# A decoder step on 8 cores: page gathers held to four in flight, token norms by square root and reciprocal

## The chip, the cores and the metric

One Trainium2 chip, all 8 cores of it, one program per core. The time of an execution is that of the slowest core, in device microseconds; the time of a kernel is the median of its runs. Cores 0 to 3 lie on one die, cores 4 to 7 on the other.

## The reference

One step of a hybrid decoder layer, for a prompt of 512 tokens and for 8 samples of one token each, with the same weights (model width 2048). Cut to what matters:

```python
h = rmsnorm(x, norm_mix_g);  pin = h @ w_in              # one projection for two head groups
y_r = rwkv7(pin[..., :RWKV_PROJ])                        # 16 recurrent heads of 64 channels
y_d = diff_attention(q, k, v)                            # 8 heads; a sample also reads 2048 past keys/values
#   k_past = cache_k[page_table], v_past = cache_v[page_table]       16 pages of 128 tokens a sample
x = x + concat(y_r, y_d) @ w_o
x = x + cross_attend(rmsnorm(x, norm_cross_g), mem_k, mem_v, w_cq, w_co)     # 4 heads, 256 memory tokens
hf = rmsnorm(x, norm_ffn_g)
x = x + (silu(hf @ w_gate) * (hf @ w_up)) @ w_down       # 5632 hidden columns
y = rmsnorm(x, final_norm_g)
# rmsnorm(x, g) = x * rsqrt(mean(x * x) + 1e-6) * g
```

## The kernel before

Each core takes 64 rows of the prompt and one sample token (65 rows, `NTOK`), and computes what its rows need of the prompt ahead of them. Matrix products in float32 are made of three products of a rounded part (`hi`, written by ACT, L227) and a remainder (`lo`, by DVE, L231), so every 1 MB block of weights passes DMA, ACT, DVE and PE in that order.

The program has four stages, each a block of its own with one hand-written instruction stream per engine: the input projection with the prompt's attention (to about 500 us), the preparation of the recurrent heads together with the sample's attention over its pages (L686 to L867, about 500 to 581 us), the scan over eight chunks, and the post stage (from L1398, about 770 us to the end), which streams 212 blocks of weights through eleven slots on SP's DMA queue: memory keys and values, `w_o`, `w_cq`, `w_co`, gate and up, down.

In the preparation stage POOL gathers 16 pages of keys and then 16 pages of values by indirect DMA, 512 KB each, into a ring of 16 slots (L694 to L700). A key page waits for nothing. A value page n waits until the scores of the round that read its slot are done (`sp0` for n = 16 to 23, `sp1` for 24 to 31, L696). Behind the sixteenth gather POOL clears `page_weights` (L702). PE meanwhile makes 48 small products (`items`, L722), in the order n, w, a for each of eight column tiles j, through five PSUM banks: a bank is written again once DVE (n, L836) or ACT (w and a, L785) has read it. All of them count in one semaphore of PE, `P`. After the items of j = 3 PE waits for key pages 0 to 7 and makes their scores (L716, `sp0`), after j = 6 for pages 8 to 15 (`sp1`). Softmax, the combination of the maps (L751) and the products with the value pages (L761, which wait for the value pages four by four) follow.

In the post stage the tokens are normalised three times. `rms(n)` on ACT (L1456): wait for the new rows `x`, square all 2048 columns with a running sum (L1459), wait for DVE's mean square (`mean_square`, L1588), then Ln (L1461) and Exp with scale -0.5 (L1463), which gives the reciprocal root `rs(n)`. Norm 1 stands in the middle of the `mv` blocks, norm 2 between `w_co` and the gate and up blocks, norm 3 at the end, where DVE multiplies the rows by `rs(3)` and the gains in two halves (L1717), and SP stores each half when it is done (L1441). Cross attention has its own Exp between norms 1 and 2 (L1498), the FFN a Sigmoid between norms 2 and 3 (L1533).

Of the kernel before, what the change touches and what calls it, by code (L numbers as in the profile page):

```python
# [16 lines left out]
D = 2048  # L17
# [3 lines left out]
PAGES = PAST // PAGE  # L21
# [24 lines left out]
FFC = D_FF // 512  # L46
# [28 lines left out]
ALU = mybir.AluOpType  # L75
# [162 lines left out]
def decoder_kernel(nc, w, vec, con, mask, xt, xtok, g_fin, memt, kc, vc, mkc, mvc, s0, pages, w2a2, g2,  # L238
                   kv_o, y_o, wkv_p, wkv_s, shift, mk_o, mv_o):
    with ExitStack() as stack:  # L240
        def sem(name):
            return stack.enter_context(nc.semaphore(name))
# [18 lines left out]
        def C(name):  # L261
            return cn[:, CON[name][0]:CON[name][1]]
# [420 lines left out]
                   + ["ws", "ov", "unit", "rates", "o4", "ys"])  # L683
        ws_zeroed = sem("page_weights_zeroed")

        with nc.Block() as block:  # L686
            @block.sync
            def _(sp):
# [2 lines left out]
            @block.gpsimd  # L691
            def _(pool):
                pool.wait_ge(outs, n_outs[0])
                for n in range(2 * PAGES):  # L694
                    if n >= SLOTS:
                        pool.wait_ge(P.sem, P.at(f"sp{(n - SLOTS) // 8}"))  # L696
                    rows = kcr if n < PAGES else vcr
                    pool.indirect_dma_start(out=ring[:, n % SLOTS, :], out_offset=None, in_=rows,
                                            in_offset=bass.IndirectOffsetOnAxis(ap=ids[:, n % PAGES:n % PAGES + 1], axis=0))\
                        .then_inc(page_in[n % SLOTS], 16)  # L700
                    if n == SLOTS - 1:
                        pool.memset(ws[:, :, :], 0.0).then_inc(ws_zeroed, 1)  # L702

            @block.tensor
            def _(pe):
                def page_wait(n):
                    pe.wait_ge(page_in[n % SLOTS], 16 * (n // SLOTS + 1))

                def page_scores(r):

                    for n in range(8 * r, 8 * r + 8):
                        page_wait(n)
                    for h in range(HEADS):
                        for g in G4:
                            at = 8 * r + 2 * g
                            mm = pe.matmul(ps[32 * g:32 * g + 16, r, 0:2 * PAGE].rearrange("p (a b) -> p a b", a=2), qz[:, h, :],  # L716
                                           ring[:, at:at + 2, h * 128:h * 128 + 128], start=(h == 0), stop=(h == HEADS - 1),
                                           tile_position=(0, 32 * g))
                    mm.then_inc(P.next(f"sp{r}"), 1)
# [34 lines left out]
                pe.wait_ge(V_.sem, V_.at("ws"))  # L754
                for m in range(PAGES // 4):
                    for g in G4:
                        page_wait(PAGES + 4 * m + g)
                    for half in range(2):
                        for g in G4:
                            n = 4 * m + g  # L760
                            mm = pe.matmul(ps[32 * g:32 * g + 32, half, :], ws[:, n, :], ring[:, n, half * 512:half * 512 + 512],  # L761
                                           start=(m == 0), stop=(m == PAGES // 4 - 1), tile_position=(0, 32 * g))
# [595 lines left out]
        def eight(b):  # L1358
# [13 lines left out]
        AF = Steps(sem("post_act"), ["yh"] + [f"h1_{b}" for b in B4] + ["sq1", "ln1", "rt1"] + [f"qt{b}" for b in B4]  # L1372
                   + [f"e{h}" for h in range(XH)] + ["pt0", "ov0", "ov1", "pt1", "oh0", "ov2", "oh1", "ov3", "oh2", "oh3"]
                   + [f"h2_{b}" for b in B4] + ["sq2", "ln2", "rt2"] + [y for n in range(FFC) for y in (f"sg{n}", f"hh{n}")]
                   + ["sq3", "ln3", "rt3"])
        VF = Steps(sem("post_dve"), ["yl"] + [f"x1_{b}" for b in B4] + [y for b in B4 for y in (f"g1_{b}", f"l1_{b}")] + ["ms1"]
                   + [f"q{b}" for b in B4] + [f"{y}{m}" for z in (("max", "neg"), ("inv", "w")) for m in range(2) for y in z] + [f"ol{h}" for h in range(XH)]
                   + [f"x2_{b}" for b in B4] + [y for b in B4 for y in (f"g2_{b}", f"l2_{b}")] + ["ms2"]
                   + [y for n in range(FFC) for y in (f"z{n}", f"h{n}", f"hl{n}")] + [f"x3_{b}" for b in B4] + ["ms3", "y0", "y1"])
# [18 lines left out]
        with nc.Block() as block:  # L1398
            @block.sync
            def _(sp):  # L1400
# [36 lines left out]
                        sp.wait_ge(outs, n_outs[0])  # L1437
                        sp.dma_start(gfin[T, :], g_fin.to_broadcast([NTOK, D])).then_inc(gf_in, 16)
                for s in range(2):
                    sp.wait_ge(VF.sem, VF.at(f"y{s}"))  # L1440
                    store(sp, y_o[:, 1024 * s:1024 * s + 1024], x[T, 1024 * s:1024 * s + 1024])  # L1441
                sp.wait_ge(state_out, 48)
                sp.wait_ge(outs, n_outs[0])
# [2 lines left out]
            def _(act):  # L1446
# [5 lines left out]
                def split_hi(n, b):  # L1452
                    act.wait_ge(VF.sem, VF.at(f"g{n}_{b}"))
                    act.activation(four(ah, b), four(tmp, b), ACT.Copy).then_inc(AF.next(f"h{n}_{b}"), 1)  # L1454

                def rms(n, to):  # L1456

                    act.wait_ge(VF.sem, VF.at(f"x{n}_3"))
                    act.activation(to, x[T, :], ACT.Square, accum_out=ss(n)).then_inc(AF.next(f"sq{n}"), 1)  # L1459
                    act.wait_ge(VF.sem, VF.at(f"ms{n}"))  # L1460
                    act.activation(rs(n), rs(n), ACT.Ln).then_inc(AF.next(f"ln{n}"), 1)  # L1461
                    act.wait_ge(AF.sem, AF.at(f"ln{n}"))
                    act.activation(rs(n), rs(n), ACT.Exp, scale=-0.5).then_inc(AF.next(f"rt{n}"), 1)  # L1463
# [63 lines left out]
                for n in range(FFC):  # L1527
                    for i in range(FF + 8 * n + (4 if n else 2), FF + 8 * n + 10):
                        W.hi(act, i)
                    act.wait_ge(W.used, FF + 8 * n + 8)  # L1530
                    if n >= 2:
                        act.wait_ge(VF.sem, VF.at(f"z{n - 2}"))
                    act.activation(sg[T, n % 2, :], ps[T, 2 * (n % 2), :], ACT.Sigmoid, scale=rs(2)).then_inc(AF.next(f"sg{n}"), 1)  # L1533
                    for i in range(FF + 8 * n + 10, FF + 8 * n + 12):
                        W.hi(act, i)
                    act.wait_ge(PF.sem, PF.at(f"ht{n}"))
                    act.activation(four(hh, n), quad(4 + n % 2), ACT.Copy).then_inc(AF.next(f"hh{n}"), 1)
                for i in range(DN + 4, NALL):
                    W.hi(act, i)
                rms(3, q_tok[T, :])  # L1540

            @block.vector
            def _(dve):
# [4 lines left out]
                def step(ins, name):  # L1548
                    ins.then_inc(VF.next(name), 1)
# [21 lines left out]
                def add_to_x(n, blocks_used):  # L1571
                    dve.wait_ge(W.used, blocks_used)
                    for b in B4:
                        cs = slice(512 * b, 512 * b + 512)
                        step(dve.tensor_tensor(x[T, cs], ps[T, OUT[n][b], :], x[T, cs], ALU.add), f"x{n}_{b}")
# [8 lines left out]
                        step(dve.tensor_tensor(four(al, b), four(tmp, b), four(ah, b).bitcast(f32), ALU.subtract), f"l{n}_{b}")  # L1584

                def mean_square(n):
                    dve.wait_ge(AF.sem, AF.at(f"sq{n}"))
                    step(dve.tensor_scalar(rs(n), ss(n), 1.0 / D, 1e-6, ALU.mult, ALU.add), f"ms{n}")  # L1588

                mixed(dve.memset(y_r[:, :, CH:OWN], 0.0), "zy")  # L1590
                mixed(dve.memset(yf[:, HEADS:, OWN - 1:OWN], 0.0), "zd")
# [80 lines left out]
                dve.wait_ge(AF.sem, AF.at("rt1"))  # L1672
# [22 lines left out]
                for n in range(FFC):  # L1695
                    for i in range(FF + 8 * n + (4 if n else 2), FF + 8 * n + 10):
                        W.lo(dve, i)
                    u = n % 2
                    dve.wait_ge(AF.sem, AF.at(f"sg{n}"))
                    dve.wait_ge(AF.sem, AF.at("rt2"))  # L1700
                    did(dve.scalar_tensor_tensor(sg[T, u, :], ps[T, 2 * u, :], rs(2), sg[T, u, :], ALU.mult, ALU.mult), f"z{n}")
                    if n >= 2:
                        dve.wait_ge(PF.sem, PF.at(f"ht{n - 2}"))
                    step(dve.scalar_tensor_tensor(hz[T, u, :], ps[T, 2 * u + 1, :], rs(2), sg[T, u, :], ALU.mult, ALU.mult), f"h{n}")
                    for i in range(FF + 8 * n + 10, FF + 8 * n + 12):
                        W.lo(dve, i)
                    dve.wait_ge(AF.sem, AF.at(f"hh{n}"))
                    step(dve.tensor_tensor(four(hl, n), quad(4 + u), four(hh, n).bitcast(f32), ALU.subtract), f"hl{n}")
                for i in range(DN + 4, NALL):
                    W.lo(dve, i)  # L1710
                add_to_x(3, NALL)
                mean_square(3)
                dve.wait_ge(AF.sem, AF.at("rt3"))
                dve.wait_ge(gf_in, 16)
                for s in range(2):
                    cs = slice(1024 * s, 1024 * s + 1024)
                    step(dve.scalar_tensor_tensor(x[T, cs], x[T, cs], rs(3), gfin[T, cs], ALU.mult, ALU.mult), f"y{s}")  # L1717

            @block.tensor
            def _(pe):  # L1720
# [308 lines left out]
```

## Time and profile before

| | |
|---|---|
| time, median of the runs | 1562.91 us (lowest 1562.72) |
| profiled execution, its own time | 1571.03 us |
| its span on the slowest core (core 0) | 1569.2 us |
| spans of the eight cores | 1546.9 to 1569.2 us |
| PE / DVE / ACT / POOL busy on core 0 | 92% / 60% / 46% / 7% |
| read from HBM by core 0 | 305.42 MB, 198 GB/s over the span |

The profiled execution took 1571.03 us, 1.83 us more than its span, and 8.1 us more than the median of the runs without a profile. Times in the rows are microseconds from the start of the span of that core. A busy share is an average over stages with different limits, so each stage is read by itself.

### The profile page before, as it was taken

How to read it: one execution, taken by the hardware profiler on the slowest of the kernel's cores; microseconds unless marked ns; L12 is line 12 of the kernel's file. 1: busy time of each engine (PE TensorE's matmuls, PEld its weight loads, DVE VectorE, ACT ScalarE, POOL GpSimd, SP SyncE). 2: the span in 40 equal slices, each digit the busy share in tenths (PEclk: the TensorE clock that was granted, in tenths of full speed). 3: DMA queues.
4: the chain of work that ended last, by engine and by line, in shares of the span. 5: the costliest groups of instructions: out<-in, count | busy, mean ns of one | idle time of the engine just before them, and what ended most of it. 6: DMA issues, size and time to landing. Idle time of an engine off the chain costs nothing.

```text
span 1569.2 us, 26861 instructions; the slowest of 8 cores (1546.9 to 1569.2 us)
## 1 busy us (share of the span) xinstructions
PE 1445.4 (92%) x11928; PEld 1114.0 (71%) x11928; DVE 946.0 (60%) x1027; ACT 724.7 (46%) x690; POOL 103.7 (7%) x110
## 2 busy tenths in 40 slices
PE   5899999999998859999899999998989999999996
PEld 4789999999998438888798877764545545554543
DVE  4533432354544557777685656564778878777775
ACT  5432222222221445555464445354576666666664
POOL 0100000000000522324100000000000000000000
PEclk9899999899999769999899999999999999999998
DMA  8144122533231850000278686689999999999992
GB/s 253 69 162 154 68 75 81 121 122 134 108 135 38 284 172 28 3 4 3 69 253 284 246 273 227 211 293 302 318 342 339 336 337 341 336 337 339 340 336 103
DMA packets 52971, 312.97 MB, mean 199 GB/s; under 512 B 7268, under 2 KB 11508, under 8 KB 18678
## 3 DMA queue, kind: packets, MB, share of 16 engines
q1 hardware_dynamic: 48216, 294.47, 55.6%
q0 software_dynamic: 4640, 16.79, 3.2%
q8 instruction: 94, 1.54, 0.4%
q14 instruction: 21, 0.17, 0.0%
HBM read 305.42 MB, written 5.81 MB: 198 GB/s over the span
## 4 chain that ended last, share of the span: by engine, by line
PE 29%; DMA 16%; DVE 3%; ACT 3%; issue 1%; DVEq 0%; ACTq 0%
DMA post_raw<-w 16%; PE ps L1726 9%; PE ps L1916 7%; PE ps L1789 6%; PE ps L1804 5%; DVE post_low L231 2%; ACT post_high L227 1%; PE ps L1874 0%; PE ps L1857 0%; ACT q_tokens L1459 0%; PE ps L1749 0%; ACT L1461 0%; ACT act_hi L1454 0%; PE ps L1825 0%; DVE q_tokens L1674 0%
## 5 line engine op out<-in xcount | busy, mean ns | idle before, releaser
L231 DVE TENSOR_TENSOR post_low<-post_raw,post_high 128x2048 fp32r<-128x2048 f32 x212 | 482.5, 2289 | 131.8 <-ACT post_high L227 131.2
L227 ACT ACTIVATE post_high<-post_raw 128x2048 fp32r<-128x2048 f32 x212 | 404.5, 1916 | 272.6 <-DMA post_raw<-w 159.2
L644 PE MATMUL ps<-h_hi,in_high 128*128 128x256 f32 (+2 forms) x1072 | 220.9, 286 | 16.5 <-DVE h_lo L519 15.5
L231 DVE TENSOR_TENSOR in_low<-in_raw,in_high 128x2048 fp32r<-128x2048 f32 x50 | 114.5, 2292 | 196.4 <-ACT in_high L227 196.4
L644 PE MATMUL ps<-h_hi,in_low 128*128 128x256 f32 (+2 forms) x1072 | 221.3, 287 | 0.0
L644 PE MATMUL ps<-h_lo,in_high 128*128 128x256 f32 (+2 forms) x1072 | 219.8, 286 | 0.0
L227 ACT ACTIVATE in_high<-in_raw 128x2048 fp32r<-128x2048 f32 x50 | 95.7, 1916 | 262.4 <-DMA in_raw<-w 262.4
L644 PEld LDWEIGHTS ps<-h_hi,in_high 128*128 128x128 f32 x1072 | 171.1, 193 | 19.2 <-DVE in_low L231 17.0
L644 PEld LDWEIGHTS ps<-h_hi,in_low 128*128 128x128 f32 x1072 | 168.7, 193 | 6.5 <-issue 6.5
L644 PEld LDWEIGHTS ps<-h_lo,in_high 128*128 128x128 f32 x1072 | 169.0, 193 | 0.0
L1916 PE MATMUL ps<-post_high,act_hi 128*65 128x512 f32 x352 | 99.1, 403 | 17.6 <-DVE post_low L231 13.7
L1916 PE MATMUL ps<-post_high,act_lo 128*65 128x512 f32 x352 | 97.1, 398 | 0.0
L1179 PE MATMUL ps<-inverse 64*64 64x64 f32 x2560 | 92.3, 222 | 4.6 <-ACT inverse L989 2.2
L1916 PE MATMUL ps<-post_low,act_hi 128*65 128x512 f32 x352 | 96.3, 395 | 0.0
L1179 PEld LDWEIGHTS ps<-inverse 64*64 64x64 f32 x2560 | 82.2, 135 | 14.0 <-ACT inverse L989 6.3
L1916 PEld LDWEIGHTS ps<-post_high,act_hi 128*65 128x65 f32 x352 | 43.6, 137 | 62.5 <-DVE post_low L231 26.8
L1789 PE MATMUL ps<-mem_hi,post_high 128*128 128x256 f32 x256 | 73.3, 286 | 0.0
L1916 PEld LDWEIGHTS ps<-post_high,act_lo 128*65 128x65 f32 x352 | 48.3, 137 | 34.4 <-issue 1.2
L1789 PE MATMUL ps<-mem_lo,post_high 128*128 128x256 f32 x256 | 72.7, 284 | 0.0
L1789 PE MATMUL ps<-mem_hi,post_low 128*128 128x256 f32 x256 | 72.5, 283 | 0.0
L1916 PEld LDWEIGHTS ps<-post_low,act_hi 128*65 128x65 f32 x352 | 48.1, 137 | 34.2 <-issue 1.0
L1726 PE MATMUL ps<-post_high,hidden_hi 128*65 128x512 f32 x176 | 49.5, 403 | 8.5 <-DVE post_low L231 7.9
(313 smaller groups left out, 1958.7 us busy)
## 6 DMA issues: line engine op xcount, KB each, us to landing
post_raw<-w SPq DMA_DIRECT2D x212, 1024.0 KB, 24.9
in_raw<-w SPq DMA_DIRECT2D x50, 1024.0 KB, 4.9
k_v_lora<-xt SPq DMA_DIRECT2D x4, 1028.0 KB, 16.5
mem<-memt SPq DMA_DIRECT2D x1, 2048.0 KB, 10.0
mk_o<-mem_keys SPq DMA_DIRECT2D x1, 2048.0 KB
cached_mem_keys<-mkc SPq DMA_DIRECT2D x1, 2048.0 KB, 15.6
cached_mem_values<-mvc SPq DMA_DIRECT2D x1, 2048.0 KB, 22.6
mv_o<-mem_values SPq DMA_DIRECT2D x1, 2048.0 KB
```

Of the source, the lines that this page charges most:

```text
L227: act.activation(self.hi_of(i), self.raw_of(i), ACT.Copy).then_inc(self.hi_done, 1)
L231: dve.tensor_tensor(self.lo_of(i), self.raw_of(i), self.hi_of(i).bitcast(f32), ALU.subtract).then_inc(self.lo_done, 1)
L644: mm = pe.matmul(ps[:, 2 * (turn[i] % 2) + s, 0:m], wt[:, k * 128:k * 128 + 128], at[:, k, a:a + m], start=(n == 0), stop=(n == len(steps) ...
L1179: mm = pe.matmul(ps[rows, 4 * q + b, n * CH:n * CH + CH], sl[rows, left, j, :], sl[rows, right, j, :], start=True, stop=True)
L1726: mm = pe.matmul(ps[T, banks[n], :], at[:, k, 0:NTOK], wt[:, n * 512:n * 512 + 512], start=(first and y == 0), stop=(last_ and y == 2))
L1789: mm = pe.matmul(ps[:, mem_bank("mk", n), 0:MEM], wt[:, k * 128:k * 128 + 128], mem[:, k, :], start=(k == 0 and y == 0), stop=(k == KT - 1 ...
L1804: mm = pe.matmul(ps[:, mem_bank("mv", n // 4) + m, :], mem[:, 4 * (n % 4) + k, m * 128:m * 128 + 128], wt[:, k * 512:k * 512 + 512], start ...
L1916: mm = pe.matmul(ps[T, 2 * (n % 2) + c // 4, :], at[:, c % 4 * 4 + k, 0:NTOK], wt[:, k * 512:k * 512 + 512], start=(c % 4 == 0 and y == 0 ...
```

## The change

Three things are changed.

1. Page gathers: from the fifth gather on, POOL waits, ahead of gather n, until page n - 4 has landed.
2. The reciprocal root of norms 1, 2 and 3: ACT takes the square root (Sqrt) and DVE then the reciprocal (`pw`), in place of Ln and Exp on ACT. A Sqrt of a constant column (`root_set`) stands ahead of the wait for the mean square.
3. Norm 3: ACT squares four column groups of 512, each as soon as DVE has added it; DVE multiplies the upper half of the gains by the upper half of the rows (`xg`) and then adds the four partial sums; the scaled result's lower half comes from DVE (`y0`), its upper half from ACT (`y1`).

```diff
+        IN_FLIGHT = 4
+
+        def page_landed(eng, n):
+            eng.wait_ge(page_in[n % SLOTS], 16 * (n // SLOTS + 1))
...
                 for n in range(2 * PAGES):
                     if n >= SLOTS:
                         pool.wait_ge(P.sem, P.at(f"sp{(n - SLOTS) // 8}"))
+                    if n >= IN_FLIGHT:
+                        page_landed(pool, n - IN_FLIGHT)
                     rows = kcr if n < PAGES else vcr
                     pool.indirect_dma_start(out=ring[:, n % SLOTS, :], out_offset=None, in_=rows,
...
                 for s in range(2):
-                    sp.wait_ge(VF.sem, VF.at(f"y{s}"))
+                    sp.wait_ge(*[(VF.sem, VF.at("y0")), (AF.sem, AF.at("y1"))][s])
                     store(sp, y_o[:, 1024 * s:1024 * s + 1024], x[T, 1024 * s:1024 * s + 1024])
...
+                def root_set(n):
+
+                    act.activation(scol[T, 1, 4:5], C("ones")[T, 0:1], ACT.Sqrt).then_inc(AF.next(f"ws{n}"), 1)
+
+                def root(n):
+                    if n < 3:
+                        root_set(n)
+                    act.wait_ge(VF.sem, VF.at(f"ms{n}"))
+                    act.activation(rs(n), rs(n), ACT.Sqrt).then_inc(AF.next(f"rt{n}"), 1)
+
                 def rms(n, to):
 
                     act.wait_ge(VF.sem, VF.at(f"x{n}_3"))
                     act.activation(to, x[T, :], ACT.Square, accum_out=ss(n)).then_inc(AF.next(f"sq{n}"), 1)
-                    act.wait_ge(VF.sem, VF.at(f"ms{n}"))
-                    act.activation(rs(n), rs(n), ACT.Ln).then_inc(AF.next(f"ln{n}"), 1)
-                    act.wait_ge(AF.sem, AF.at(f"ln{n}"))
-                    act.activation(rs(n), rs(n), ACT.Exp, scale=-0.5).then_inc(AF.next(f"rt{n}"), 1)
+                    root(n)
...
-                rms(3, q_tok[T, :])
+                root_set(3)
+                for b in B4:
+                    cs = slice(512 * b, 512 * b + 512)
+                    act.wait_ge(VF.sem, VF.at(f"x3_{b}"))
+                    act.activation(q_tok[T, cs], x[T, cs], ACT.Square, accum_out=scol[T, 0, 4 + b:5 + b]).then_inc(AF.next(f"sq3_{b}"), 1)
+                root(3)
+                act.wait_ge(VF.sem, VF.at("pw3"))
+                act.activation(x[T, 1024:], gfin[T, 1024:], ACT.Copy, scale=rs(3)).then_inc(AF.next("y1"), 1)
...
                 def mean_square(n):
-                    dve.wait_ge(AF.sem, AF.at(f"sq{n}"))
-                    step(dve.tensor_scalar(rs(n), ss(n), 1.0 / D, 1e-6, ALU.mult, ALU.add), f"ms{n}")
+                    if n < 3:
+                        dve.wait_ge(AF.sem, AF.at(f"sq{n}"))
+                    else:
+                        dve.wait_ge(AF.sem, AF.at("sq3_3"))
+                        did(dve.reduce_sum(ss(3), scol[T, 0, 4:8], AX.X), "ss3")
+                    did(dve.tensor_scalar(rs(n), ss(n), 1.0 / D, 1e-6, ALU.mult, ALU.add), f"ms{n}")
+                    dve.wait_ge(AF.sem, AF.at(f"rt{n}"))
+                    did(dve.reciprocal(rs(n), rs(n)), f"pw{n}")
...
                 add_to_x(3, NALL)
+                dve.wait_ge(gf_in, 16)
+                dve.wait_ge(VF.sem, VF.at("x3_3"))
+                step(dve.tensor_tensor(gfin[T, 1024:], x[T, 1024:], gfin[T, 1024:], ALU.mult), "xg")
                 mean_square(3)
-                dve.wait_ge(AF.sem, AF.at("rt3"))
-                dve.wait_ge(gf_in, 16)
-                for s in range(2):
-                    cs = slice(1024 * s, 1024 * s + 1024)
-                    step(dve.scalar_tensor_tensor(x[T, cs], x[T, cs], rs(3), gfin[T, cs], ALU.mult, ALU.mult), f"y{s}")
+                step(dve.scalar_tensor_tensor(x[T, 0:1024], x[T, 0:1024], rs(3), gfin[T, 0:1024], ALU.mult, ALU.mult), "y0")
```

Left out: the names of the new steps in the semaphore lists, PE's waits for pages under their new name, a wait of ACT for `pw2` ahead of the first Sigmoid, and two waits of DVE that the reciprocal on the same engine replaces.

## Rows read from the trace of the kernel before

**Rows 1.** Page: chain that ended last, by line, share of the span.
```profile
DMA post_raw<-w 16%; PE ps L1726 9%; PE ps L1916 7%; PE ps L1789 6%; PE ps L1804 5%; DVE post_low L231 2%; ACT post_high L227 1%; PE ps L1874 0%; PE ps L1857 0%; ACT q_tokens L1459 0%; PE ps L1749 0%; ACT L1461 0%; ACT act_hi L1454 0%; PE ps L1825 0%; DVE q_tokens L1674 0%
```

**Rows 2.** Spans by core: us, mean granted TensorE clock.
```profile
core 4: 1557.7 us, clock 0.969
```

**Rows 3.** Core 0: L698 (ns min/median/max, first, last), then timeline (start, us).
```profile
L698 POOL DMA_INDIRECT page_ring<-kc,page_rows x16: 933/937/1117, 506.2 to 525.4; - x16
...
510.38 1.13 PE L733 MATMUL ps<-kk_sq,cn 128*128 128x258 f32 x4
...
513.25 0.43 DVE L836 TENSOR_SCALAR kk_norm<-ps 128x258 f32<-128x258 f32 x1 [4.36 <-PE ps L738]
...
531.67 4.59 PE L716 MATMUL ps<-page_ring,sample_q 128*16 128x256 f32 x64
```

**Rows 4.** Core 3, timeline of the same stretch (in brackets: idle before, releaser).
```profile
497.15 1.01 POOL L698 DMA_INDIRECT page_ring<-kc,page_rows  x1 [450.72 <-SPq L686]
...
502.15 2.04 PE L733 MATMUL ps<-kk_sq,cn 128*128 128x258 f32 x4
...
516.98 0.43 DVE L836 TENSOR_SCALAR kk_norm<-ps 128x258 f32<-128x258 f32 x1 [16.44 <-remote]
...
528.07 3.65 PE L716 MATMUL ps<-page_ring,sample_q 128*16 128x256 f32 x64
```

**Rows 5.** Core 4, timeline of the same stretch.
```profile
503.18 1.02 POOL L698 DMA_INDIRECT page_ring<-kc,page_rows  x1 [455.89 <-SPq L686]
...
521.58 4.97 PE L716 MATMUL ps<-page_ring,sample_q 128*16 128x256 f32 x64 [5.48 <-DMA page_ring<-kc,page_rows]
```

**Rows 6.** Core 0: value gathers, landing of L698's gathers, first product with value pages.
```profile
L698 POOL DMA_INDIRECT page_ring<-vc,page_rows x16: 934/938/1893, 536.6 to 558.6; - x16
...
DMA to landing us min/median/max: 7.9/8.5/9.1
...
568.06 8.60 PE L761 MATMUL ps<-page_ring,page_weights 128*32 128x512 f32 x64
```

**Rows 7.** Core 0 by stretch (last: PEclk, DMA share, GB/s); a DMA issue row.
```profile
520.00:525.00 5.00, 3.96 (x8) 1.67 (x6) 3.06 (x5) 0.48 (x1) 3.89 (x4) 0.50 1.01 325
...
in_raw<-w SPq DMA_DIRECT2D x50, 1024.0 KB, 4.9
```

**Rows 8.** Core 0, timeline of the end.
```profile
1555.61 2.48 DVE L1575 TENSOR_TENSOR x_tokens<-ps,x_tokens 65x512 f32<-65x512 f32 x4 [4.59 <-PE ps L1726]
1558.12 1.91 ACT L1459 ACTIVATE q_tokens<-x_tokens 65x2048 f32<-65x2048 f32 x1 [9.43 <-DVE x_tokens L1575]
1559.94 0.19 ACT L1459 ACTIVATION_READ_ACCUMULATOR q_tokens<-x_tokens 65x1 f32 x1
1560.14 1.28 ACT L1461 ACT_TABLE_LOAD   x1
1560.16 0.15 DVE L1588 TENSOR_SCALAR token_cols<-token_cols 65x1 f32<-65x1 f32 x1 [2.07 <-ACT q_tokens L1459]
1561.44 0.20 ACT L1461 ACTIVATE token_cols<-token_cols 65x1 f32<-65x1 f32 x1
1561.66 1.28 ACT L1463 ACT_TABLE_LOAD   x1
...
1563.19 2.48 DVE L1717 SCALAR_TENSOR_TENSOR x_tokens<-x_tokens,token_cols,g_final 65x1024 f32<-65x1024 f32 x2 [2.88 <-ACT token_cols L1463]
1564.50 1.53 SPq L277 DMA_DIRECT2D y_o<-x_tokens  x2
```

**Rows 9.** Core 0, timeline around norm 1.
```profile
965.48 7.31 ACT L227 ACTIVATE post_high<-post_raw 128x2048 fp32r<-128x2048 f32 x4
...
969.75 0.73 PE L1804 MATMUL ps<-post_high,mem_hi 128*128 128x512 f32 x2 [0.38 <-DVE post_low L231]
```

**Rows 10.** Core 0, timeline: the first Exp of cross attention.
```profile
1072.63 0.47 ACT L1498 ACTIVATE cross_exps<-ps,token_cols 65x256 f32<-65x256 f32 x1 [2.34 <-DVE token_cols L1679]
```

**Rows 11.** Core 0 by stretch, around norm 2 (columns as in rows 7).
```profile
1140.00:1150.00 10.00, 7.08 (x27) 3.86 (x27) 5.10 (x10) 7.23 (x12) 0.00 (x0) 0.83 1.02 324
```

More of the change, by code:

```diff
@@ L705, in _ @@
             def _(pe):
-                def page_wait(n):
-                    pe.wait_ge(page_in[n % SLOTS], 16 * (n // SLOTS + 1))
                 def page_scores(r):
                     for n in range(8 * r, 8 * r + 8):
-                        page_wait(n)
+                        page_landed(pe, n)
                     for h in range(HEADS):
@@ L756, in _ @@
                     for g in G4:
-                        page_wait(PAGES + 4 * m + g)
+                        page_landed(pe, PAGES + 4 * m + g)
                     for half in range(2):
@@ L1371, in decoder_kernel @@
                    + [f"ht{n}" for n in range(FFC)])
-        AF = Steps(sem("post_act"), ["yh"] + [f"h1_{b}" for b in B4] + ["sq1", "ln1", "rt1"] + [f"qt{b}" for b in B4]
+        AF = Steps(sem("post_act"), ["yh"] + [f"h1_{b}" for b in B4] + ["sq1", "ws1", "rt1"] + [f"qt{b}" for b in B4]
                    + [f"e{h}" for h in range(XH)] + ["pt0", "ov0", "ov1", "pt1", "oh0", "ov2", "oh1", "ov3", "oh2", "oh3"]
-                   + [f"h2_{b}" for b in B4] + ["sq2", "ln2", "rt2"] + [y for n in range(FFC) for y in (f"sg{n}", f"hh{n}")]
-                   + ["sq3", "ln3", "rt3"])
-        VF = Steps(sem("post_dve"), ["yl"] + [f"x1_{b}" for b in B4] + [y for b in B4 for y in (f"g1_{b}", f"l1_{b}")] + ["ms1"]
+                   + [f"h2_{b}" for b in B4] + ["sq2", "ws2", "rt2"] + [y for n in range(FFC) for y in (f"sg{n}", f"hh{n}")]
+                   + ["ws3"] + [f"sq3_{b}" for b in B4] + ["rt3", "y1"])
+        VF = Steps(sem("post_dve"), ["yl"] + [f"x1_{b}" for b in B4] + [y for b in B4 for y in (f"g1_{b}", f"l1_{b}")] + ["ms1", "pw1"]
                    + [f"q{b}" for b in B4] + [f"{y}{m}" for z in (("max", "neg"), ("inv", "w")) for m in range(2) for y in z] + [f"ol{h}" for h in range(XH)]
-                   + [f"x2_{b}" for b in B4] + [y for b in B4 for y in (f"g2_{b}", f"l2_{b}")] + ["ms2"]
-                   + [y for n in range(FFC) for y in (f"z{n}", f"h{n}", f"hl{n}")] + [f"x3_{b}" for b in B4] + ["ms3", "y0", "y1"])
+                   + [f"x2_{b}" for b in B4] + [y for b in B4 for y in (f"g2_{b}", f"l2_{b}")] + ["ms2", "pw2"]
+                   + [y for n in range(FFC) for y in (f"z{n}", f"h{n}", f"hl{n}")] + [f"x3_{b}" for b in B4] + ["xg", "ss3", "ms3", "pw3", "y0"])
         ss, rs = (lambda n: scol[T, 0, n:n + 1]), (lambda n: scol[T, 1, n:n + 1])
@@ L1532, in _ @@
                         act.wait_ge(VF.sem, VF.at(f"z{n - 2}"))
+                    if n == 0:
+                        act.wait_ge(VF.sem, VF.at("pw2"))
                     act.activation(sg[T, n % 2, :], ps[T, 2 * (n % 2), :], ACT.Sigmoid, scale=rs(2)).then_inc(AF.next(f"sg{n}"), 1)
@@ L1671, in _ @@
                 dve.wait_ge(W.used, CO)
-                dve.wait_ge(AF.sem, AF.at("rt1"))
                 for b in B4:
@@ L1699, in _ @@
                     dve.wait_ge(AF.sem, AF.at(f"sg{n}"))
-                    dve.wait_ge(AF.sem, AF.at("rt2"))
                     did(dve.scalar_tensor_tensor(sg[T, u, :], ps[T, 2 * u, :], rs(2), sg[T, u, :], ALU.mult, ALU.mult), f"z{n}")
```

## The prediction

> **What bounds the kernel now.** I read the spans of the cores first, then the page's chain, then the two stretches that the change touches, as timelines, and last the busy time by stretch.
>
> The chain [rows 1] ends in the post stage: waiting for blocks of weights is its largest entry, then PE's products with them. Around norm 2 the DMA engines are full, share 1.02 at 324 GB/s [rows 11]. From there on, time that PE saves is time that it waits for the next block, up to the last block. Behind that lies a tail that nothing covers: the last adds, norm 3 and the stores [rows 8]. So a gain counts in full in three places: before the stream is full, where it moves the whole stream earlier; in the tail; and nowhere else.
>
> The preparation stage is such an early place, and here the cores differ. From the first key gather to the scores of pages 0 to 7 core 4 takes 521.58 - 503.18 = 18.4 us, and PE's last wait ahead of them is for a page [rows 5]. Core 0 takes 531.67 - 506.2 = 25.5 us [rows 3], core 3 30.9 us [rows 4], without a wait for a page: they are held up by something else. The reader is to see it in one product: core 3's PE starts the second `n` product at 502.15, and DVE, idle, gets to read it at 516.98, 16.44 us after its last work, with a releaser that the profile doesn't know [rows 4]. On core 0 the same hand-over takes from 510.38 to 513.25 and DVE idles 4.36 us [rows 3]. Work of DVE that waits for nothing of PE runs on meanwhile. Cores 1 and 2 show it too, cores 5 to 7 don't. It falls together with the key gathers, which come every 1.28 us (19.2 us for 15 steps [rows 3]); the value gathers, as dense (1.47 us [rows 6]), show next to nothing of it. Why it happens, no view shows.
>
> **Part 1, the gathers.** Removed: nothing. Added: 28 waits on POOL. What is queued behind them is the next gather and the clearing of `page_weights`, which DVE wants only at the end of the stage; who waits for the gathers is PE, at the scores and at L761.
>
> Do the waits cost transfer time? Toward the end of the key gathers the engines are full, share 1.01 at 325 GB/s [rows 7]: a page of 0.524 MB then takes 1.6 us. A landing took 8.5 us from its issue [rows 6], which is 8.5 / 1.6 = 5.3 pages under way: the latency is a queue, not a distance. A block of 1 MB that finds the engines free lands in 4.9 us [rows 7], so half as much needs no more than 4.9 us, plus 0.94 us in which POOL makes the request [rows 3]: 5.8 us at most. Four pages are 4 x 1.6 = 6.4 us of work. So the queue need not run dry, and the pages land when they landed before: I take 0. The bounds are a gain and a loss. Loss: if the 8.5 us stay with only four under way, four pages take 8.5 us; value page 15 is issued at 3 x 1.47 + 3 x 8.5 = 29.9 us and lands at 38.4 us after the first, before at 22.0 + 7.9 = 29.9 us. L761 has 568.06 - (558.6 + 7.9) = 1.6 us to spare [rows 6], so it costs 8.5 - 1.6 = 6.9 us. Gain: if the hold-up goes, core 0 reaches the scores as core 4 does, 25.5 - 18.4 = 7.1 us earlier, and no more, as the pages themselves are then late.
>
> Does it go? For it: it lies where most gathers are queued. Against: on core 3 it begins near 503, when five gathers had been issued and the first pages were landing, so about four were under way, which the change still allows; and the value gathers are no sparser and run without it. I take no gain, and price the gain as a rival.
>
> A second thing speaks against asking late. POOL's request took 0.94 us in the median and 1.89 us at worst [rows 6]. The Trainium skill (SBUF — State Buffer, on who interferes with whom) says that requests written by POOL starve while DVE runs an operation that takes both ports they share. This row agrees that requests can be drawn out. Where it strikes, three pages, 4.8 us, are still queued ahead, so 1.89 us is covered.
>
> **Part 2, the root.** Before: two table loads of 1.28 us and two operations of 0.20 us on ACT, the first load beginning as the Square ends (1560.14), while DVE's mean square (1560.16, 0.15 us) that Ln waits for is still running: a load doesn't wait for the operation's data [rows 8]. After: one load, started by `root_set`, its operation of 0.20 us, Sqrt 0.20 us, reciprocal 0.15 us (as the other one-column operation of DVE [rows 8]). No Sqrt is in this trace; 0.20 us is what both Ln and Exp took. ACT is free 1.28 us earlier, less some hops.
>
> Norm 1: ACT's next block starts at 965.48; PE, busy with older blocks till then, idled 0.38 us for it at 969.75 [rows 9]. Gain 0.38 us, not 1.28. Against it, cross attention must now load Exp's table again. ACT idles 2.34 us ahead of that Exp [rows 10]; a load of 1.28 us, which doesn't wait for data, fits. If it stood behind the wait it would cost 1.28 us. I take 0.
>
> Norm 2: the same 1.28 us on ACT, but with the DMA engines full [rows 11] they buy nothing: 0. DVE's new wait for ACT stands ahead of a `lo` part that waits for ACT's next `hi` anyway.
>
> The skill (ScalarE: Activation LUTs, on table sets) says that Ln and Exp share a set and need one load. The trace has two [rows 8], and by its count Part 2 would save no load in the tail but the one that is hidden: by the page the tail's gain below would be 1.28 us less. The rows decide.
>
> **Part 3, the tail** [rows 8]. Before: the adds end at 1555.61 + 2.48 = 1558.09, the halves of the result at 1563.19 + 2.48 = 1565.67: 7.58 us. After: ACT has long been idle (9.43 us), so the table load is done ahead. The squares follow the adds at 0.62 us; a group of 512 takes some 0.6 + 0.19 us (a quarter of 1.91, and a fixed part), so the last ends near 1559.3. DVE meanwhile does `xg`, half of 2.48 = 1.24 us, to 1559.35; this is the path. Then the sum of four 0.15, mean square 0.15, Sqrt 0.20, reciprocal 0.15, and `y0` 1.24, with ACT's half (about 1.1) beside it, and six hops of 0.04 us (1558.09 to 1558.12, 1563.15 to 1563.19): 1.24 + 0.65 + 1.24 + 0.24 = 3.37 us, 4.2 less. The stores, 1.2 us apart before, are now issued together: the second waits for the first's issue, 0.3 us, and both share the engines; 260 KB at 325 GB/s is 0.8 us. So 0.3 to 0.8 us comes back; I take 0.5. Gain 3.7 us. If Square didn't run under Sqrt's table there would be another load, 1.28 us; it runs without one after Sigmoid here (nothing between idle and 1558.12), so I take 0.
>
> **Sum**: 0 - 0.4 - 0 - 3.7 = -4.1 us on core 0, 1569.2 to 1565.1. It is made on the profiled execution (1571.03), 8.1 us above the median without a profile. I apply the difference to the median: 1562.91 - 4.1 = 1558.8. That the profile costs 8.1 us is also near what the hold-up costs core 0 (7.1): it may be less, or absent, in runs without a profile, which lowers the chance of a gain from it.
>
> **Rivals.**
> A, the hold-up goes. Core 0 then ends at 1569.2 - 4.1 - 7.1 = 1558.0 and remains the slowest, since core 4, which has nothing to win there, ends at 1557.7 - 4.1 [rows 2]. Time: 1562.91 - 11.2 = 1551.7. For it: the size and place of the hold-up. Against: its beginning with few gathers under way.
> B, slower: gathers in rounds of 8.5 us. It decides once a page with four under way needs over 6.4 us from issue to landing, and L761's 1.6 us are used up. Full price 6.9 - 4.1 = +2.8: 1565.7; half of it, 1562.3. For it: a page counts as landed with its slowest part, and queues that finish early then wait. Against: the 4.9 us of a whole free block.
> C, the gathers do nothing and the tables do less than said: Exp's load on the path (+1.28), Square's load (+1.28): 1561.4.
>
> **How the numbers follow.** Forecast 0.48, A 0.30, B 0.12, C 0.10. Forecast's own range, with 0.5 us either way for the stores and 1.5 us for gathers a little late: 1557 to 1561. The range for 8 in 10 takes in A, and half of B: 1550 to 1563. About 2%, 31 us, is what a measurement of this kernel can tell from no change; no case comes near it: faster 0.01, same 0.97, slower 0.02.
>
> **What would show it.** In the profile after: landings near 6.4 us (right) or 8.5 us with the gathers over 2 us apart (B); time from the first gather to the scores near 25 us on core 0 and 31 us on core 3 (forecast) or 18 us (A); one table load in norms 1 and 2, Exp's in ACT's idle time ahead of L1498, none between the last add and the stores; 3.4 us from the last add to `y0`. What would make it wrong: a gain or loss in the preparation stage that isn't the hold-up's, or a transfer of the stores slower than taken.

## The result, and the profile after

The changed kernel takes 1551.5 us in the median, the kernel before 1564.0 us on the same chips: a ratio of 0.9922, with a 95% interval of 0.9908 to 0.9937, so 12.2 us (9.9 to 14.4) less. Ratios, and the executions counted below, leave out those in which the cores of a die ran at a visibly lower clock; the two medians take in all, hence 12.2 and not 12.5 us. That is within 2%, as forecast, but three times the 4.1 us of the likeliest case; it is what rival A, "the hold-up goes", priced at 11.2 us.

The spans of the cores, to be read beside [rows 2] and the 1569.2 us of core 0 before:

```profile
core 0: 1539.5 us, clock 0.973
core 1: 1551.5 us, clock 0.965
...
core 3: 1549.4 us, clock 0.971
core 4: 1548.2 us, clock 0.970
...
die 0 (median of its cores): 1547.4 us, clock 0.971
die 1 (median of its cores): 1544.8 us, clock 0.970
```

Before, the medians of the two dies were 1564.2 and 1553.0 us. The cores that had the hold-up lost 11 to 30 us, the others 6 to 10. These are two single executions, and the one of before was 7 us above its median: core 0's 30 us is more than the change explains.

**The gathers.** The stretch of [rows 4], core 3, in the timeline after (start, duration in us; in brackets the idle time before, and what ended it):

```profile
501.75 1.02 POOL L706 DMA_INDIRECT page_ring<-kc,page_rows  x1 [454.94 <-SPq L692]
...
506.48 2.08 PE L738 MATMUL ps<-kk_sq,cn 128*128 128x258 f32 x4
...
509.14 0.76 DVE L841 TENSOR_SCALAR kk_norm<-ps 128x258 f32<-128x258 f32 x2 [4.27 <-PE ps L738]
...
510.58 0.94 POOL L706 DMA_INDIRECT page_ring<-kc,page_rows  x1 [2.74 <-DMA page_ring<-kc,page_rows]
...
519.86 4.47 PE L721 MATMUL ps<-page_ring,sample_q 128*16 128x256 f32 x48 [2.88 <-DMA page_ring<-kc,page_rows]
```

The second product is read 2.7 us after it starts, not 14.8 us [rows 4], and PE is named as the releaser, not `remote`, which stands for one that the core's records don't hold. From the first key gather to the scores it is now 18.1 us in place of 30.9, and PE's last wait is for a page, as on core 4 before [rows 5]. All eight cores lie between 17.2 and 18.5 us. It isn't gone altogether: later, among the value gathers, core 2 still has a wait of this kind.

```profile
539.58 0.76 DVE L841 TENSOR_SCALAR kk_norm<-ps 128x258 f32<-128x258 f32 x2 [5.47 <-remote]
539.66 0.84 ACT L790 ACTIVATE cum<-ps,vt 128x258 f32<-128x258 f32 x2 [6.89 <-remote]
```

Core 0's gathers by line (ns, first and last start), and their landings, beside [rows 3, 6]:

```profile
L706 POOL DMA_INDIRECT page_ring<-kc,page_rows x16: 937/941/1832, 498.6 to 522.9; - x16
L706 POOL DMA_INDIRECT page_ring<-vc,page_rows x16: 939/939/1756, 524.9 to 552.4; - x16
...
DMA to landing us min/median/max: 6.0/6.4/7.6
```

Gathers come every 1.62 us (24.3 us for 15 steps), not every 1.28, and land in 6.4 us, not 8.5. The worst request still takes 1.83 us (1.89 before).

**The norms and the tail.** Norm 1 on core 1, one table load in place of two:

```profile
956.00 1.28 ACT L1463 ACT_TABLE_LOAD   x1
...
957.29 0.20 ACT L1463 ACTIVATE token_cols<-cn 65x1 f32<-65x1 f32 x1
957.40 0.19 ACT L1469 ACTIVATE token_cols<-token_cols 65x1 f32<-65x1 f32 x1
...
957.50 3.70 ACT L227 ACTIVATE post_high<-post_raw 128x2048 fp32r<-128x2048 f32 x2
```

The first Exp of cross attention, which must now load its table, beside [rows 10]: the load begins when ACT runs out of work, and 2.14 us of idle time remain behind it.

```profile
1063.34 1.28 ACT L1510 ACT_TABLE_LOAD   x1
...
1066.76 0.47 ACT L1510 ACTIVATE cross_exps<-ps,token_cols 65x256 f32<-65x256 f32 x1 [2.14 <-DVE token_cols L1705]
```

The tail on core 1, beside [rows 8]:

```profile
1534.21 1.28 ACT L1463 ACT_TABLE_LOAD   x1
...
1541.03 2.48 DVE L1596 TENSOR_TENSOR x_tokens<-ps,x_tokens 65x512 f32<-65x512 f32 x4 [4.51 <-PE ps L1750]
...
1543.61 1.22 DVE L1739 TENSOR_TENSOR g_final<-x_tokens,g_final 65x1024 f32<-65x1024 f32 x1
...
1544.76 0.14 DVE L1612 TENSOR_REDUCE token_cols<-token_cols 65x1 f32<-65x4 f32 x1
1544.94 0.15 DVE L1613 TENSOR_SCALAR token_cols<-token_cols 65x1 f32<-65x1 f32 x1
1545.12 0.20 ACT L1469 ACTIVATE token_cols<-token_cols 65x1 f32<-65x1 f32 x1 [0.81 <-DVE token_cols L1613]
1545.42 0.16 DVE L1615 RECIPROCAL token_cols<-token_cols 65x1 f32<-65x1 f32 x1 [0.34 <-ACT token_cols L1469]
...
1545.62 1.28 DVE L1741 SCALAR_TENSOR_TENSOR x_tokens<-x_tokens,token_cols,g_final 65x1024 f32<-65x1024 f32 x1
1546.92 0.81 SPq L277 DMA_DIRECT2D y_o<-x_tokens  x2
```

From the end of the last add (1543.51) to the end of `y0` (1546.90) it is 3.39 us. The span ends at 1551.5, 4.6 us behind `y0`; before, 3.5 us on core 0. Over all cores (medians) the time from the last add to the end of the span fell from 10.99 to 7.91 us, so by 3.1.

The post stage itself is as it was: waiting for blocks of weights is the chain's largest entry, and the engines are full around norm 2 (last: PEclk, DMA share, GB/s), beside [rows 11]:

```profile
1140.00:1150.00 10.00, 7.11 (x25) 3.53 (x24) 7.55 (x7) 9.97 (x9) 0.00 (x0) 0.84 1.00 328
```

So some 8 us come from the hold-up and some 3.5 us from the norms. Whether this sum is right, and what the hold-up is, the experiments are to show.

### The profile page after: what moved, and what is told of

It reads as the page before. It is cut to its first block, busy times and chain, and to the rows that moved or that the text cites. A ratio compares the mean times of both kernels' runs of the same rounds, so it can differ in the third digit from the quotient of the medians.

```text
span 1551.5 us, 26880 instructions; the slowest of 8 cores (1539.5 to 1551.5 us)
## 1 busy us (share of the span) xinstructions
PE 1439.8 (93%) x11928; PEld 1113.7 (72%) x11928; DVE 946.5 (61%) x1031; ACT 723.4 (47%) x695; POOL 104.6 (7%) x110
## 4 chain that ended last, share of the span: by engine, by line
PE 30%; DMA 15%; DVE 3%; ACT 2%; issue 1%; DVEq 0%; ACTq 0%
DMA post_raw<-w 15%; PE ps L1750 9%; PE ps L1940 6%; PE ps L1813 6%; PE ps L1828 6%; DVE post_low L231 2%; ACT post_high L227 1%; PE ps L1881 1%; PE ps L1898 0%; PE ps L1773 0%; DVE q_tokens L1700 0%; DVE x_tokens L1596 0%; PE ps L1849 0%; PE ps L1783 0%; DVE gate_sigmoid L1726 0%
## 5 line engine op out<-in xcount | busy, mean ns | idle before, releaser
L644 PE MATMUL ps<-h_hi,in_high 128*128 128x256 f32 (+2 forms) x1072 | 220.3, 286 | 17.0 <-DVE h_lo L519 15.5
L1940 PE MATMUL ps<-post_high,act_hi 128*65 128x512 f32 x352 | 98.9, 403 | 12.2 <-DVE post_low L231 9.4
## 6 DMA issues: line engine op xcount, KB each, us to landing
cached_mem_values<-mvc SPq DMA_DIRECT2D x1, 2048.0 KB, 21.2
```

The costliest lines, as they stand in the source:

```text
L644: mm = pe.matmul(ps[:, 2 * (turn[i] % 2) + s, 0:m], wt[:, k * 128:k * 128 + 128], at[:, k, a:a + m], start=(n == 0), stop=(n == len(steps) ...
L1940: mm = pe.matmul(ps[T, 2 * (n % 2) + c // 4, :], at[:, c % 4 * 4 + k, 0:NTOK], wt[:, k * 512:k * 512 + 512], start=(c % 4 == 0 and y == 0 ...
```

## The experiments

All ratios are to the kernel before on the same chip. "The stretch" is the time from the first key page asked for to the first scores, by core.

### Which part: the waits alone, the norms alone

The waits alone, put into the kernel before:

```diff
                         pool.wait_ge(P.sem, P.at(f"sp{(n - SLOTS) // 8}"))
+                    if n >= 4:
+                        m = n - 4
+                        pool.wait_ge(page_in[m % SLOTS], 16 * (m // SLOTS + 1))
```

> The kernel before with the wait on the fourth page back alone; norms as before. Theory 1 (the hold-up of TensorE's hand-overs to VectorE and ScalarE on cores 0 to 3 comes from gathers queued far ahead, and goes with them): first key gather to first scores is 17 to 19 us on every core, the stage on cores 0 to 3 loses 6 to 8 us, the kernel gains 7 to 9 of the 11.5 us. Theory 2 (the gain is the norms'): 0 to 1 us, and 25 to 31 us from first gather to scores on cores 0 to 3. Landings near 6.4 us under both.

Measured: 0.9947 (0.9933 to 0.9960), so 8.3 us less (6.3 to 10.5). The stretch is 16.5 to 18.7 us on all cores.

The norms alone, the changed kernel without its waits:

```diff
-                    if n >= IN_FLIGHT:
-                        page_landed(pool, n - IN_FLIGHT)
```

> The changed kernel without its wait on the fourth page back: norms and last column groups alone. Theory 1: the hold-up stays (25 to 31 us from first key gather to scores on cores 0 to 3, landings of keys at 8 to 12 us), and the gain is 3 to 4 us, 3.1 of it behind the last add and 0.4 in norm 1. Theory 2: 10 to 12 us.

Measured: 0.9986 (0.9967 to 1.0006), 2.2 us less (-1 to 5), which holds the 3 to 4 us expected, without setting it apart from nothing. The tail in its profile is that of the changed kernel, 3.38 and 7.89 us. The hold-up stays, but it has changed sides: the stretch is 15.9 to 18.5 us on cores 0 to 3 and 25.8 to 30.4 us on cores 4 to 7. Core 5's list of waits:

```profile
ACT cum L788 <- remote: 17.6, 2, 13.7
DVE kk_norm L839 <- remote: 14.9, 2, 9.2
```

What follows: the waits bring about 8 us; that the norms bring the rest agrees with the second run, but isn't shown by its time. And the hold-up belongs to one die, but not always to cores 0 to 3. The spans are a sign of it without a trace: in the 80 executions of the kernel before that were compared with these experiments, the longest core of one die was always 5.9 to 21.6 us above that of the other. They fall into four sets, each from another chip: in two this was always the first die, in one always the second, in the fourth the second in 25 of 26. With the waits alone the two differ by 2.8 us at most, in five executions. The sign also suggests that the waits don't end the hold-up every time: in 3 of the 20 executions of the changed kernel one die's longest core is 9.7 to 12.2 us above the other's, and these take 1557.9 to 1560.2 us; in the other 17 it is 5.5 us at most.

The waits on the key gathers alone (`if 4 <= n < SLOTS`):

> The kernel before with the wait on the fourth page back for the key gathers alone; value gathers as before. Theory 1: the whole gain of the wait lies in the key stretch, so 7 to 9 us as with the wait on all, and value landings of 8 to 10 us again. Rival (the value gathers' landings of 6.4 us bring part of it): 3 to 5 us.

Measured: 0.9954 (0.9938 to 0.9969), 7.2 us less; value landings of 7.2 to 8.9 us by core. With an interval of 4.8 to 9.7 us this can't be told from the 8.3 us of the waits on all gathers, so the gain is that of the key gathers in the main; 1 us or so from the others is neither shown nor ruled out.

### Not the instruction, and not four or eight

A wait that is always fulfilled, ahead of key gathers 4 to 15:

```diff
+                    if 4 <= n < SLOTS:
+                        pool.wait_ge(cn_in, 16)
```

> The kernel before with one more wait on GpSimd ahead of key gathers 4 to 15, on a load that landed long before, so that it costs its instruction and holds nothing back. Theory 1: the hold-up stays, time within 1 us of before. Rival (it is the extra instruction between two gathers that lets the hand-overs through, not what it waits for): first gather to scores 17 to 19 us on cores 0 to 3 and a gain of 6 to 8 us.

Measured: 0.9998 (0.9986 to 1.0010); the stretch is 25.3 to 30.6 us on cores 4 to 7. It isn't the instruction.

The waits with eight, and with six, in place of four:

> The kernel before with a wait on the eighth page back in place of the fourth; norms as before. Theory 1 (gathers standing behind one another cause the hold-up, which in the kernel before sets in about when the fifth is asked for): with eight the hold-up still comes, first key gather to first scores stays at 24 to 31 us on the cores of one die, gain under 3 us. Rival (it is the key gathers 9 to 16, or any wait on a landing, that matters): 17 to 19 us on all cores and a gain of 8 us as with four.

> The kernel before with the wait on the sixth page back. If the hold-up needs some five or more gathers asked for 1.2 us apart, it shows on one die for the few us after the first six and goes then: first gather to scores 19 to 24 us, a gain of 3 to 7 us. If it comes and goes with the spacing alone, 17 to 19 us and a gain near 8; if it lasts once begun, no gain, as with eight.

Measured: with eight 1.0007 (0.9984 to 1.0030), the stretch 26.2 to 30.6 us on cores 0 to 3. With six 0.9984 (0.9952 to 1.0016), no gain either, and the stretch is 31.5 to 35.7 us on cores 4 to 7, longer than before. There the waits hold nothing back before the tenth gather: the first nine come every 1.26 us, the later ones at 1.2 to 2.2 us, yet the hold-up goes on. The first two outcomes that were written down for six fell, the third ("it lasts once begun") came. Both runs still fit two causes: gathers that queue up in the DMA engines, or gathers asked for in quick succession.

### Bytes, or requests?

Gathers of half rows, 256 KB in place of 512:

```diff
-        kcr, vcr = kc.rearrange("a p n -> (a p) n"), ...
+        kcr, vcr = kc.rearrange("a p (h n) -> (a p h) n", h=2), ...
-                    pool.indirect_dma_start(out=ring[:, n % SLOTS, :], ...
+                    pool.indirect_dma_start(out=ring[:, n % SLOTS, 0:512], ...
```

> The kernel before with gathers of half rows: 256 KB each, as many gathers, asked for as densely and as far ahead as before. Half of each page is left out and the other half stands in for it in both halves of the matrix work, which keeps its old size. Theory 1a (what counts is how many gathers stand unfinished, since the smaller ones land before the next is asked for): landings of 3 to 4 us, first gather to scores 17 to 19 us on all cores, a gain of 7 us or more. Theory 1b (the dense asking on GpSimd alone does it, whatever the size): first gather to scores stays above 24 us on the cores of one die.

Measured: 1.0008 (0.9987 to 1.0029). The stretch is 26.3 to 32.9 us on cores 0 to 3 and 13.3 to 14.4 us on cores 4 to 7, where a gather lands in 3.7 to 4.0 us. Core 1 by stretch (busy us of PE, PE's weight loads, DVE, ACT, POOL; PEclk, DMA share, GB/s):

```profile
510.00:515.00 5.00, 0.00 (x0) 0.00 (x0) 0.00 (x0) 0.00 (x0) 3.92 (x5) 0.50 0.75 229
515.00:520.00 5.00, 0.00 (x0) 0.00 (x0) 0.00 (x0) 0.00 (x0) 4.05 (x5) 0.50 0.74 225
```

And the end of it in core 1's timeline:

```profile
525.01 0.76 DVE L836 TENSOR_SCALAR kk_norm<-ps 128x258 f32<-128x258 f32 x2 [21.60 <-remote]
```

For ten microseconds nothing but POOL works, and the DMA engines are only three quarters busy: no queue of transfers keeps them busy here, and the hold-up is as long as ever. Nor are many gathers unfinished: at 3.7 to 4.0 us a landing (taken from the other die, as the held-up cores' records give none) and one every 1.23 us it is some three, an estimate, and fewer than the four that the waits allow. Theory 1a falls, and with it the "queued far ahead" of theory 1.

Spacing without any wait for a page: a clearing of 0.55 us between the gathers.

```diff
+                    if 4 <= n < SLOTS:
+                        if n > 4:
+                            pool.wait_ge(paced, n - 4)
+                        pool.memset(ws[:, :, :], 0.0).then_inc(paced, 1)
```

> The kernel before with no wait on any landing; in its place a clearing of the page weights (0.55 us each in the trace) between key gathers 4 to 15, so that GpSimd asks for one every 1.8 us in place of every 1.2. Theory 1e (the dense asking on GpSimd holds the hand-overs up, and any spacing to about the 1.6 us that a page takes ends it): first key gather to first scores 17 to 20 us on all cores, a gain of 6 to 8 us as with the wait on the fourth page back. Rival (it is the wait on landed data, which keeps GpSimd idle, that matters; a GpSimd that works between the gathers holds the others up as before): 24 us or more on the cores of one die, no gain.

Measured: 0.9948 (0.9918 to 0.9977), 8.1 us less. So spacing to 1.65 us does by itself what the waits do. Like the waits, it doesn't do so every time: of nine executions seven took 1551.0 to 1553.6 us, two 1559.6 and 1569.5. The profile is of the 1559.6, and there the stretch is 16.8 to 17.7 us on cores 0 to 3, 20.0 to 21.2 on cores 4 to 6 and 29.5 on core 7, whose timeline has

```profile
503.16 0.54 POOL L701 MEMSET page_weights<- 128x512 f32 x1
...
503.86 0.94 POOL L703 DMA_INDIRECT page_ring<-kc,page_rows  x1 [0.16 <-issue]
...
510.21 0.76 DVE L842 TENSOR_SCALAR kk_norm<-ps 128x258 f32<-128x258 f32 x2 [10.02 <-remote]
```

### The asking by itself

The same amount of data, asked for by SyncE as plain loads, as deep as the ring allows:

```diff
+                    sp.dma_start(out=ring[:, n % SLOTS, :], in_=rows[128 * (n % PAGES):128 * (n % PAGES) + 128, :])\
+                        .then_inc(page_in[n % SLOTS], 16)
-                    pool.indirect_dma_start(out=ring[:, n % SLOTS, :], out_offset=None, in_=rows, ...
```

> The kernel before with the 32 gathers replaced by plain loads of 32 fixed pages of the same size, issued by SyncE without any wait but the ring's; which pages are read is left out. All 16 key pages are then asked for within a few us, deeper than before. Theory 1c (any deep queue of page loads holds the hand-overs up): first load to scores 24 us or more on the cores of one die, no gain. Theory 1d (it belongs to GpSimd's gathers): no hold-up, first load to scores 14 to 19 us on all cores, a gain of 7 us or more.

Measured: 0.9925 (0.9909 to 0.9941), 11.7 us less, with the old norms; 3.4 us more than the waits gained. The stretch is 14.7 to 18.3 us on all cores, and no wait in it has an unknown releaser. Core 1's loads (ns, first and last), and their landings:

```profile
L694 SPq DMA_DIRECT2D page_ring<-kc x16: 327/658/1863, 501.6 to 512.4; - x16
...
DMA to landing us min/median/max: 4.8/13.1/19.7
```

These loads stand in a queue up to 19.7 us long, far longer than the gathers ever did, and hold nobody up. Now the opposite: the same loads, and beside them on GpSimd 16 gathers of 16 KB that nobody needs.

```diff
+                for n in range(PAGES):
+                    pool.indirect_dma_start(out=ws[:, n, :], out_offset=None, in_=small,
+                                            in_offset=bass.IndirectOffsetOnAxis(ap=ids[:, n:n + 1], axis=0))\
+                        .then_inc(small_in, 16)
+                pool.wait_ge(small_in, 16 * PAGES)
```

> The kernel with SyncE's loads of fixed pages (which pages are read is left out), and on GpSimd in the place of the key gathers 16 small ones of 128 rows of 128 bytes each, 16 KB, whose data nobody uses. Theory 1b (it is the asking on GpSimd, 128 rows every 1.2 us, that holds the hand-overs up, with next to no bytes of its own): hold-up again, first page load to scores 24 us or more on the cores of one die, and little or nothing left of the 13 us that the loads by SyncE gained. Rival (only gathers that carry the pages hold the others up): first load to scores 14 to 19 us on all cores, time within 2 us of 1550.

Measured: 0.9994 (0.9977 to 1.0011): the whole gain is gone. The stretch is 26.9 to 31.1 us on cores 0 to 3 and 15.5 to 20.9 on cores 4 to 7. Core 1's timeline:

```profile
504.71 1.13 PE L738 MATMUL ps<-kk_sq,cn 128*128 128x258 f32 x4
...
518.38 0.94 POOL L703 DMA_INDIRECT page_weights<-kc,page_rows  x1 [0.27 <-issue]
522.74 0.43 DVE L841 TENSOR_SCALAR kk_norm<-ps 128x258 f32<-128x258 f32 x1 [19.31 <-remote]
...
523.22 1.22 PE L743 MATMUL ps<-k_v_lora,lora_up 64*128 64x256 f32 x2 [16.31 <-issue]
...
523.54 0.84 ACT L790 ACTIVATE cum<-ps,vt 128x258 f32<-128x258 f32 x2 [17.49 <-remote]
```

Sixteen requests of 128 rows, 1.21 us apart and 0.26 MB in all, keep products that PE starts from 504.71 on from DVE until 522.74, 4.4 us after the last of them was begun. So it is the asking on GpSimd that does it, and the pages need not be among what it asks for. This run alone doesn't tell the asking from a queue of gathers, since POOL's wait for the small ones ends at 524.40, 6.0 us after the last was begun, which makes some five unfinished (an estimate, 6.0 / 1.21); the run with half rows does, by the estimate there. Small gathers without any loads beside them were not tried: here the DMA engines were full (share 0.94 and 0.98 in the two halves of 500 to 520 us on core 1).

### The tail, by halves

The changed kernel with its last norm in one piece, and beside it the changed kernel again:

```diff
-                for b in B4:
-                    cs = slice(512 * b, 512 * b + 512)
-                    act.wait_ge(VF.sem, VF.at(f"x3_{b}"))
-                    act.activation(q_tok[T, cs], x[T, cs], ACT.Square, accum_out=scol[T, 0, 4 + b:5 + b])...
+                act.wait_ge(VF.sem, VF.at("x3_3"))
+                act.activation(q_tok[T, :], x[T, :], ACT.Square, accum_out=ss(3)).then_inc(AF.next("sq3"), 1)
```

(and both products on DVE, as before.)

> The changed kernel with its last norm in one piece: square root and reciprocal, but one square over 2048 columns and both products on VectorE. From the end of the last add to the end of the last product: 2.07 of square, 0.15, 0.20, 0.16 and 2.48, so about 5.1 us (7.58 before, 3.39 with the column groups). Theory: 1 to 2 us slower than the changed kernel, since the stores behind give some 1 us of the 1.7 back. Rival (the column groups bring nothing, since the stores end the span): within 0.5 us of it.

> The changed kernel again, beside the others: 0.992 of before, within 1 us of 1551.5; first key gather to first scores 17 to 19 us on all cores.

Measured: 0.9943 (0.9924 to 0.9963) and 0.9918 (0.9892 to 0.9944), medians of 1551.4 and 1550.7 us; the intervals overlap, so the times don't tell which expectation holds; besides, in four of the twelve executions of the first (1555.4 to 1561.9 us) the dies are 6.4 to 12.5 us apart, so that what is left of the hold-up blurs the comparison. The traces do. In one piece, core 0:

```profile
1534.91 1.91 ACT L1556 ACTIVATE q_tokens<-x_tokens 65x2048 f32<-65x2048 f32 x1 [7.43 <-DVE x_tokens L1592]
...
1537.70 2.48 DVE L1733 SCALAR_TENSOR_TENSOR x_tokens<-x_tokens,token_cols,g_final 65x1024 f32<-65x1024 f32 x2
```

From the last add to the last product it takes 5.30 us on every core, against 7.58 before and 3.39 with the groups; from there to the end of the span 3.41 in the median, as before, against 4.52 with the groups. So the roots take 10.99 to 8.71 us, 2.3 less, and the groups 8.71 to 7.91, 0.8 less: of the 1.9 us that the groups save ahead of the stores, 1.1 comes back behind them.

## Why the prediction was right or wrong

**Where it failed.** The step is in part 1: "Does it go? ... I take no gain". The hold-up went from the key stretch of the profiled execution, and the waits alone brought 8.3 us, where the sum had 0 and rival A 7.1. The measured time lies in the range of 1550 to 1563 only because that range took in rival A. And that A came so near is in part luck: its 7.1 us were read off core 0 alone, while from the first key gather to the scan the stage became 5.9 us shorter on core 0, 3.6 on core 2, and 10 on cores 1 and 3. Two arguments against it were read from rows that were true and didn't bear on it. "It begins ... about four were under way, which the change still allows" counts gathers under way, and that isn't what matters: with 256 KB gathers the DMA engines are three quarters busy, and with 16 KB ones the pages' bytes are not GpSimd's at all, yet both runs are held up, the first with some three under way. What the change altered is the row that the prediction gave beside it, one gather every 1.28 us, now 1.62. "The value gathers are no sparser and run without it" is nearly true of the kernel before, where core 3 alone has a wait with an unknown releaser beside them (2.50 us), but they are slower (1.47 us), and they aren't immune, as core 2 of the changed kernel shows (5.47 and 6.89 us). Why they hold up less was not tried.

**A second wrong turn**, in the sum: that the hold-up "may be less, or absent, in runs without a profile". It lowered the chance of A. The difference between the dies speaks for its being there in all 80 executions compared; that the profiled one was longer than the median needed no such reason, since the executions of before that were compared lie between 1558 and 1578 us.

**Right**: that the queue doesn't run dry (landings of 6.4 us, as worked out from 4 x 1.6); so rival B didn't come, and PE waits for no value page at L766 on any core. Core 4, where there was nothing to win, needs 69.7 us for the stage in place of 68.1, so a price of B's kind is 1.6 us at most there. One load in norms 1 and 2, the one of Exp hidden in ACT's idle time (rival C didn't come), none between the last add and the stores, and 3.39 us to `y0` where 3.37 was worked out.

**Mis-sized**: the stores. "I take 0.5" was 1.1 us, since both are issued at once behind `y0`, whereas before the first one went 1.3 us ahead. So the tail gave 3.1 us, not 3.7. With 0.4 in norm 1, which no run here sets apart, the norms come to 3.5; with the 8.3 us of the waits 11.8, and 12.2 were measured.

**What the hold-up is, and what stays open.** Shown: requests for gathers on GpSimd, 1.2 us apart, delay what PE hands over to DVE and ACT, on the cores of one die; spaced at 1.6 us they mostly don't. A longer queue of page loads by SyncE doesn't do it, one more instruction between the gathers doesn't end it, and the gathers need not carry the pages. A low clock isn't what sets the held-up cores apart: the granted clock is 0.50, the lower level of 1.2 GHz, on core 0 of the kernel before [rows 7], but also on core 4 of the changed kernel from 505 to 510 us, without a hold-up. Part of the density may itself be an effect: in the kernel before, the key gathers come every 1.21 to 1.29 us on cores 0 to 3 and every 1.35 to 1.41 us on cores 4 to 7; with the norms alone, where the hold-up has changed sides, so has this (1.42 to 1.43 and 1.25 to 1.32 us). The Trainium skill (DMA: Bandwidth & Descriptors, on SWDGE vs HWDGE vs iDMA) says that for a transfer asked for on GpSimd a program there computes the descriptors and writes them into rings in SBUF, while for SyncE's hardware makes them. The pair of runs with loads by SyncE agrees that the path matters, as the small gathers beside them bring the hold-up back; it doesn't show which part of the path. The Trainium skill (SBUF — State Buffer, on who interferes with whom) also says that in SBUF only VectorE and GpSimd get in each other's way, and that TensorE and ScalarE wait for nobody. If this is all, GpSimd couldn't hold up a product of PE; the 19.31 us above, which the same loads without the small gathers don't have, say that there is some way in which it does, in SBUF or outside it. Whether the product itself was late or only the signal of its end isn't shown: PE's ends in a profile are modelled. Nor is it shown why one die has it and which, nor whether a core is held up by its own requests or by its neighbours'. Loads by SyncE of the pages that the table names were not tried.

## What to carry to other kernels

Where an engine waits long for a short product with a releaser that the trace doesn't know, look at what GpSimd issues in the same microseconds, and on which die; ask for gathers as fast as the pages arrive (here one in 1.6 us), not as fast as GpSimd can ask. A wait on the landing of an earlier one paces them by itself, if it is near enough: on the fourth back it did, on the sixth or eighth it did not. It costs little as long as the pages under way are worth more time than one landing takes (here 4 x 1.6 us, and 6.4 us a landing). Look at many executions, as one may still have the wait. A tail behind the last block of weights is worth its full price, but count what is given back where two stores now start together.

## What was unexpected of the hardware

- Sixteen gathers of 16 KB, 1.21 us apart on GpSimd, left DVE idle for 19.3 us and ACT for 17.5 ahead of PE's products; plain loads with landings of up to 19.7 us kept nobody.
- This struck the four cores of one die and not the other four, by the spans the same die in nearly all executions on a chip (79 of 80), and not the same on every chip.
- Once begun it can last: with six gathers allowed it went on when the requests had slowed, and the stretch grew to 31.5 to 35.7 us; in the small-gather run it ended 4.4 us after the last request was begun, before POOL's wait for that gather was over.
